# Half of the adaptive-conditioning product handed from TensorE to GpSimd in a two-block transformer kernel

### What is the reference?

```python
cond = jax.nn.silu(c)                     # 1 x 1024
mod = cond @ w_ada[l] + b_ada[l]          # w_ada: 1024 x 6144, 24 MB
sh_m, sc_m, g_m, sh_f, sc_f, g_f = jnp.split(mod[:, None, :], 6, axis=-1)
h = _rms(x, norm_mix[l]) * (1.0 + sc_m) + sh_m
...
x = x + g_m * (mixed @ w_out[l])
h = _rms(x, norm_ffn[l]) * (1.0 + sc_f) + sh_f
x = x + g_f * _moe(h, ...)
```

### What does the change do?

Groups 0, 1, 2 and 6, 7, 8, the three of each layer that stood between the projections, are taken from TensorE. For each, GpSimd multiplies the whole 2 MB group in place by the conditioning vector (per partition and chunk), and halves the eight chunks three times by additions, to one row of 512 numbers per partition. It works on 4096 + 2048 + 1024 + 512 = 7680 elements of each partition. TensorE then sums over the partitions with one matmul per group (`ada_parts`), three in a row, inside the last normalisation of each layer. The ring slot of such a group is free when GpSimd has finished it. The other six groups stay on TensorE where 3, 4, 5 and 9, 10, 11 were. `qk_raw` now lies in the memory of `sc`, which makes room for the new tiles.

```diff
@@ -201,7 +201,6 @@
     const_tiles[True] = place_pack(True, first)
     vec_rows = sb("vec_rows", [P, 2, P], where=first)
     lam_in = sb("lam_in", [P, 4, DEPTH * HEAD], where=first)
-    qk_raw = sb("qk_raw", [P, 8, T], where=first)
     qk = sb("qk", [P, 8, T], where=first)
     bc_qk = sb("bc_qk", [P, 8, T], where=first)
     va = sb("va", [P, NB, 512], where=first)
@@ -209,6 +208,7 @@
     gate = x_in[:, :, :].rearrange("p b d -> p (b d)").rearrange("p (c t) -> p c t", c=KC)
     yT = sb("yT", [P, KC, T], where=first)
     sc = sb("sc", [P, 8, W3], where=first)
+    qk_raw = sc[:, :, :].rearrange("p h n -> p (h n)")[:, 0:8 * T].rearrange("p (c t) -> p c t", c=8)
     sf = sb("sf", [P, 4, W3], where=first)
     zs = sb("zs", [P, 4, W3], where=first)
     ls = sb("ls", [P, 4, W3], where=first)
@@ -219,6 +219,8 @@
     lam = sb("lam", [P, 8], where=first)
     logf = sb("logf", [P, NB, HB], where=first)
     cumq = sb("cumq", [P, NB * HB], where=first)
+    mod_part = sb("mod_part", [P, 3, 512], where=first)
+    pick_row = sb("pick_row", [P, 64], where=first)
     x_stats = sb("x_stats", [P, NB, 2, 6], where=first)
     x_mean = sb("x_mean", [P, NB, 2], where=first)
     x_rstd = sb("x_rstd", [P, NB], where=first)
@@ -335,6 +337,8 @@
     for j in range(2):
         group(f"wo{j}", a["w_out_2"][0], 512 * j, 512 * j + 512)
     place = {name: g for g, (name, _) in enumerate(groups)}
+    POOL_ADA = (0, 1, 2, 6, 7, 8)
+    PE_ADA = (3, 4, 5, 9, 10, 11)
     NG = len(groups)
 
     def slot_view(slot, k, n):
@@ -519,6 +523,7 @@
                 full(mm, tag + "mean")
             if aside:
                 ada(aside)
+                ada_parts()
             bank = take(tag + "var")
             for c in range(KC):
                 if c % 2 == 0:
@@ -602,19 +607,36 @@
         def ada(n):
 
 
-            for g in range(ada.g, ada.g + n):
-                if g == 0:
+            for g in PE_ADA[ada.done:ada.done + n]:
+                if g == PE_ADA[0]:
                     pe.wait_ge(ev("cond"), 1)
                 w = weights(f"ada{g}")
                 for i in range(2):
                     for q in range(4):
                         k = 2 * q + i
                         mm = pe.matmul(psum[32 * q:32 * q + 32, BANKS, :], condT[:, k, 32 - g:64 - g], w[:, k, :],
-                                       start=(g == 0 and i == 0), stop=(g == 11 and i == 1), skip_group_check=True)
+                                       start=(g == PE_ADA[0] and i == 0), stop=(g == PE_ADA[-1] and i == 1),
+                                       skip_group_check=True)
                 mm.then_inc(ev("ada"), 1)
-                slot_last[place[f"ada{g}"]] = (ev("ada"), g + 1)
-            ada.g += n
-        ada.g = 0
+                slot_last[place[f"ada{g}"]] = (ev("ada"), ada.done + 1)
+                ada.done += 1
+        ada.done = 0
+
+        def ada_parts():
+
+            for g in POOL_ADA[3 * ada_parts.l:3 * ada_parts.l + 3]:
+                n = POOL_ADA.index(g)
+                if n == 0:
+                    pe.wait_ge(ev("pick_row"), 1)
+                pe.wait_ge(ev("mod_part"), n + 1)
+                mm = pe.matmul(psum[32 * (n % 3):32 * (n % 3) + 32, BANKS, :], pick_row[:, 32 - g:64 - g],
+                               mod_part[:, n % 3, :], start=False, stop=False, skip_group_check=True)
+            mm.then_inc(ev("parts_used"), 1)
+            ada_parts.l += 1
+        ada_parts.l = 0
+
+        for n, g in enumerate(POOL_ADA):
+            slot_last[place[f"ada{g}"]] = (ev("mod_part"), n + 1)
 
         def turn_head(l, tag, h):
 
@@ -689,7 +711,6 @@
                 tokens(f"{L}bv{b}", w, hT, b, 0, 256 + HB)
             features(f"{L}gb", w, hT, 256 + HB, 2)
             last_of(f"bvfg{l}", f"{L}gb")
-            ada(1)
             w = weights(f"va{l}")
             tokens(f"{L}va0", w, hT, 0, 0, 512)
 
@@ -1293,6 +1312,20 @@
         pool.dma_start(rel_bias[:, :], a["rel_bias_2"]).then_inc(ev("bcast_in"), 16)
         pool.dma_start(w_router[:, :, :], a["w_router_2"][0].rearrange("(k p) n -> p k n", p=P))\
             .then_inc(ev("bcast_in"), 16)
+        pool.wait_ge(ev("cond"), 1)
+        for n, g in enumerate(POOL_ADA):
+            at = place[f"ada{g}"]
+            pool.wait_ge(slot_full[at % RING], 16 * (at // RING + 1))
+            w = slot_view(at % RING, KC, 512)
+            if n >= 3:
+                pool.wait_ge(ev("parts_used"), 1)
+            pool.tensor_tensor(w, w, condT[:, :, 32:33].broadcast_to([P, KC, 512]), ALU.mult)                .then_inc(ev("part_sum"), 1)
+            pool.wait_ge(ev("part_sum"), 3 * n + 1)
+            pool.tensor_tensor(w[:, 0:4, :], w[:, 0:4, :], w[:, 4:8, :], ALU.add).then_inc(ev("part_sum"), 1)
+            pool.wait_ge(ev("part_sum"), 3 * n + 2)
+            pool.tensor_tensor(w[:, 0:2, :], w[:, 0:2, :], w[:, 2:4, :], ALU.add).then_inc(ev("part_sum"), 1)
+            pool.wait_ge(ev("part_sum"), 3 * n + 3)
+            pool.tensor_tensor(mod_part[:, n % 3, :], w[:, 0, :], w[:, 1, :], ALU.add)                .then_inc(ev("mod_part"), 1)
         pool.wait_ge(ev("h_ready"), 4 * (DEPTH + 2))
         pool.dma_start(b_dn[:, :], a["b_dn_2"][0]).then_inc(ev("b_dn_in"), 16)
         for part in range(2):
@@ -1618,6 +1651,8 @@
         ch.after(dve.memset(eps[:, 0:1], LN_EPS), ev("means_set"))
         ch.after(dve.memset(eps[:, 1:2], RMS_EPS), ev("means_set"))
         ch.after(dve.memset(condT[:, :, :], 0.0), ev("means_set"))
+        ch.after(dve.memset(pick_row[:, :], 0.0))
+        ch.after(dve.memset(pick_row[:, 32:33], 1.0), ev("pick_row"))
         for b in range(NB):
             dve.wait_ge(ev(f"x_in{b}"), 16)
             for j in range(2):
@@ -1771,7 +1806,7 @@
             norm(L, True, xT if l == DEPTH - 1 else hT)
 
 
-        dve.wait_ge(ev("ada"), 12)
+        dve.wait_ge(ev("ada"), len(PE_ADA))
         ch.after(dve.tensor_copy(mod_rows[:, :], psum[:, BANKS, :]), ev("mod_rows"))
         ch.free(dve.tensor_tensor(modT[:, :].rearrange("p (g i) -> p i g", i=4),
                                   product(dve, "mod")[:, 0:48].rearrange("p (i g) -> p i g", i=4),
```

### Where does the old version spend its time?

The page is one execution under the profiler, slowest core; times in us unless marked ns, Lnnn a source line. Parts: engine busy times, 40 slices in busy tenths (PEclk is TensorE's granted clock), DMA queues, the critical chain, the costliest instruction groups (busy, mean ns, idle before and its releaser), DMA issues.

```text
span 1694.8 us, 19305 instructions
## 1 busy us (share of the span) xinstructions
PE 1578.6 (93%) x7907; PEld 925.1 (55%) x7907; DVE 394.2 (23%) x889; ACT 298.7 (18%) x584; POOL 19.6 (1%) x40
## 2 busy tenths in 40 slices
PE   7989999998999999979999999999999999999895
PEld 6858787785887778853343434443433333333332
DVE  2442113412444381222111111111111111111101
ACT  1324104323222431030011101110111010010100
POOL 4000000000000000000000000000000000000000
PEclk9999999998999999979999999999999999999997
DMA  9664644546322424639999999999999999999993
GB/s 265 178 228 156 229 169 160 192 145 237 131 100 75 149 100 149 262 132 404 425 428 428 428 429 428 428 429 428 428 428 429 428 428 428 429 428 427 428 428 135
DMA packets 83760, 515.17 MB, mean 304 GB/s; under 512 B 4872, under 2 KB 8248, under 8 KB 59128
## 3 DMA queue, kind: packets, MB, share of 16 engines
q1 hardware_dynamic: 82488, 513.43, 75.1%
q0 software_dynamic: 1184, 0.92, 0.7%
q10 hardware_dynamic: 32, 0.01, 0.0%
HBM read 511.20 MB, written 3.15 MB: 303 GB/s over the span
## 4 chain that ended last, share of the span: by engine, by line
PE 75%; DMA 16%; DVE 4%; ACT 2%; issue 2%; SPq 0%; DVEq 0%; ACTq 0%
PE psum L467 25%; PE psum L1050 19%; PE psum L1122 11%; DMA w_down<-in_w_gu 8%; DMA ring<-in_w_gu 6%; PE psum L1023 4%; DMA ring<-in_w_in 3%; PE psum L476 3%; PE psum L1033 2%; PE psum L1041 2%; PE psum L526 1%; PE psum L507 1%; PE psum L612 1%; PE psum L1110 1%; DVE hidden L2021 1%
## 5 line engine op out<-in xcount | busy, mean ns | idle before, releaser
L467 PE MATMUL psum<-spare,ring 128*128 128x256 f32 x1504 | 336.4, 384 | 4.8 <-ACT spare L1351 4.3
L467 PEld LDWEIGHTS psum<-spare,ring 128*128 128x128 f32 x1504 | 286.9, 192 | 52.9 <-issue 13.0
L1050 PE MATMUL psum<-ring,hg 128*64 128x512 f32 x1024 | 229.6, 596 | 7.6 <-DMA ring<-in_w_gu 7.6
L1050 PE MATMUL psum<-w_down,hg 128*64 128x512 f32 x768 | 172.5, 596 | 7.6 <-DMA w_down<-in_w_gu 7.6
L1050 PEld LDWEIGHTS psum<-ring,hg 128*64 128x64 f32 x1024 | 69.9, 137 | 151.4 <-issue 136.3
L2012 DVE TENSOR_SCALAR gu<-psum 128x512 f32<-128x512 f32 x32 | 22.1, 692 | 520.6 <-PE psum L1050 520.6
L1122 PE MATMUL psum<-ring,hiddenT 128*64 128x512 f32 x512 | 113.4, 595 | 13.9 <-ACT hiddenT L1568 10.9
L1050 PEld LDWEIGHTS psum<-w_down,hg 128*64 128x64 f32 x768 | 52.3, 137 | 119.5 <-issue 104.8
L1122 PE MATMUL psum<-w_down,hiddenT 128*64 128x512 f32 x384 | 88.3, 609 | 12.9 <-issue 7.7
L1122 PEld LDWEIGHTS psum<-ring,hiddenT 128*64 128x64 f32 x512 | 38.0, 137 | 79.0 <-issue 79.0
L1564 ACT ACTIVATE hidden<-gu 128x512 f32<-128x512 f32 x32 | 20.2, 630 | 308.9 <-DVE gu L2012 308.9
(11 more groups left out here) (389 smaller groups left out, 1366.3 us busy)
## 6 DMA issues: line engine op xcount, KB each, us to landing
ring<-in_w_gu SPq DMA_DIRECT2D x64, 2048.0 KB, 25.8
w_down<-in_w_gu SPq DMA_DIRECT2D x48, 2048.0 KB, 26.3
ring<-in_w_dn SPq DMA_DIRECT2D x32, 2048.0 KB, 30.0
ring<-in_w_in SPq DMA_DIRECT2D x24, 2048.0 KB, 9.0
w_down<-in_w_dn SPq DMA_DIRECT2D x24, 2048.0 KB, 29.2
spare<-in_w_gu SPq DMA_DIRECT2D x16, 2048.0 KB, 27.2
ring<-in_w_ada SPq DMA_DIRECT2D x12, 2048.0 KB, 9.2
spare<-in_w_dn SPq DMA_DIRECT2D x8, 2048.0 KB, 31.8
```

The source lines that it names most:

```text
L467: mm = pe.matmul(bank[0:m, c * T:(c + 1) * T], w[:, k, c0 + c * P:c0 + c * P + m], src[:, k, :], start=(i == 0), stop=(i == k_n - 1))
L1050: mm = pe.matmul(psum[half * CAP:(half + 1) * CAP, 4 + part, :], hg[:, k, side, :], w[:, c0:c0 + 512], start=False, stop=(k == KC - 1), sk ...
```

### What were the times without the change?

| | before |
|---|---|
| median of three runs | 1695.86 us |
| the profiled execution: its time, its span | 1696.67 us, 1694.8 us |
| TensorE busy | 1578.6 us (93%) |
| VectorE busy | 394.2 us (23%) |
| ScalarE busy | 298.7 us (18%) |
| GpSimd busy | 19.6 us (1%) |
| mean granted TensorE clock | 0.977 |
| memory traffic in the slices from about 760 us on | 404 to 429 GB/s |
| share of the chain that ended last | PE 75%, DMA 16%, DVE 4%, ACT 2% |

### What did the forecast say?

TensorE, 93% busy, bounds the first block. Four groups at 1.85 us give 7.4 us, two others 0 to 0.2, less 1.8 for partial sums: about 5.6 net; 1 to 2 back for VectorE leaves 1691.5 us, range 1687.5 to 1698.

### What happened to the run time?

The kernel now needs 0.93% more time.

The kernel with the change takes 1711.82 us, the median of four runs (1709.29 to 1713.69), against 1696.42 us for the kernel before (four runs). The ratio is 1.0093, with a 95% interval of 1.0076 to 1.0111: 15.4 us slower, where 1691.5 us had been forecast. The profiled execution after has a span of 1710.2 us.

A forecast was written before the change was run, and what follows sets the result against it.

The forecast's parts named there:

- the allowance for VectorE: Layer 1, products before the logarithm: VectorE may run slower while GpSimd streams through the same memory, 1 to 2 us back.
- TensorE's relief: First block: six groups leave TensorE, two rounds of three matmuls are added; net about 5.6 us gained.
- the two ahead of existing waits: Groups before layer 0's 5.7 us weight wait and layer 1's forget gate logarithm: they give 0 to 0.2 us.
- the partial sums: Last normalisations of each layer: a round of three added matmuls costs 0.9 us, 1.8 us in all.
- GpSimd's speed: Shown by no row; at twice VectorE's time, 7680 elements take about 18 us a group, so no wait expected.
- The other side: Both layers: GpSimd needs over 40 us a group, slots and partial sums stop TensorE, about 1715 us; slower's chance 0.17.
- The stream of expert weights: Expert stage: streams at some 428 GB/s once mixers give back memory, so an earlier start carries through to the end.

The follow-up runs named there:

- all four of the experiments: Against the changed kernel: GpSimd's long instructions left out (1685.94 us), kept in layer 0 alone (1688.48), cut short (1692.61), layer 1's started after the rotation (1702.39).

### Why was the prediction wrong?

The forecast was 1691.5 us, and the kernel takes 1711.82 us, 15.4 us more than the kernel before instead of 4.4 us less (the forecast started from 1695.86 us).

**The main cause.** GpSimd's long instructions block VectorE. While one runs, VectorE's products and additions of two SBUF tensors, and its tensor_scalar instructions on one, do not finish until it has ended, whatever their size: one of 8 numbers per partition took 6.88 us instead of 0.17 us under a GpSimd product of 7.2 us. Two sequences of small VectorE instructions in layer 1 that TensorE waits for, the rotation of queries and keys and the forget gate's logarithm, so made TensorE wait 7.6 and 14.2 us. With GpSimd's products and first two additions left out, and all else of the change in place, the kernel took 1685.94 us, 25.9 us less. With the same arithmetic cut into instructions of 512 elements it took 1692.61 us, and with GpSimd's work moved behind the rotation in layer 1, 1702.39 us.

**The step that failed** was the allowance for VectorE. The forecast said that VectorE may run slower while GpSimd streams through the same memory: "I take 1 to 2 us back for that". It named the right two engines and the right place, the products on the way to the logarithm, but thought of a slowdown by some share. The traces show an exclusive wait for a whole instruction. Measured by the start of the expert stage, the term is 23.8 us (772.33 us, against 748.50 us without the arithmetic): 7.6 us for the rotation, 11.9 us more for the logarithm, 3.0 us in TensorE's work behind these two waits, where TensorE's granted clock was 0.78 from 260 to 270 us and 0.55 from 317 to 323 us, and 2.0 us in layer 0, less 0.8 us won back later. The 2.0 us of layer 0 are no wait for VectorE: the weights that TensorE waits for near 101 us came 0.4 us later, and the 16 matmuls behind them took 10.17 us instead of 8.63 us (granted clock 0.68 and 0.85 from 101 to 111 us). Each kernel was profiled once, so whether GpSimd's work caused these 2.0 us is open.

The Trainium skill, in "SBUF — State Buffer", section "Who interferes with whom", has the blocking as a rule. VectorE and GpSimd share one pair of SBUF ports under an exclusive lock; a VectorE instruction with two SBUF inputs contends for it with a GpSimd instruction that reads SBUF, and so does one in a two-port mode, which tensor_scalar can enter. Whoever issues first has the pair for the whole instruction, and "the other **fully blocks** (not throttle)". The trace agrees for both kinds, with 5.12 us for 0.69 us (two SBUF inputs) and 4.82 us for 0.23 us (tensor_scalar), and so it does for a VectorE instruction with at most one SBUF input outside those modes, which by the section does not contend: the product with one input from PSUM took 0.69 us beside GpSimd's 7.03 us.

**TensorE's relief was right in sum, in part by luck.** Four of the six groups were to give 1.85 us each, the two ahead of existing waits nothing, and the partial sums to cost 1.8 us: 5.6 us net, 2.8 us in each layer. Without GpSimd's long instructions the expert stage starts 5.6 us earlier (748.50 for 754.07 us), and the partial sums took 0.85 us twice. The two waits that TensorE had there anyway grew as was argued, for the weights in layer 0 from 5.7 to 7.1 us and for the logarithm in layer 1 from 0.2 to 2.3 us. But layer 0 gave 4.2 us (the matmuls for the rotated queries and keys of layer 1 start at 250.73 for 254.94 us), and the rest, layer 1 above all, 1.4 us. Behind the wait for weights 16 matmuls took 8.63 us for 9.77 us, and behind the wait for the logarithm TensorE's granted clock was 0.96 from 290 to 330 us for 1.00 before. The forecast had no term for the clock, and the two differences nearly cancel. That run took 10.5 us less than the kernel before: besides the 5.6 us, its profile shows 3.4 us less waiting at the very end, which the forecast did not foresee, and the rest lies within the spread of the runs.

**GpSimd's speed was right.** It was put at about 18 us a group, twice VectorE's time, and a group took 15.4 to 16.8 us: 1.7 ns an element for the product with a broadcast factor, 2.2 ns for an addition (4.51 us for 2048). The Trainium skill, in "GPSIMD Engine Reference", section "4.1 Engine selection", puts elementwise work with two inputs at about twice VectorE's time; the additions here, beside VectorE's 1.15 ns an element, come to 1.9 times.

**The other side was named with nearly the right time and the wrong cause.** About 1715 us was to come if GpSimd needed more than 40 us a group, so that slots and partial sums stopped TensorE. It needed less than half of that, though its groups did not start together near 93 us, as that sum had it, but at 57.3, 106.6 and 123.3 us. The partial sums were ready at 140 and 325 us for a use at 200 and 408 us. The slots did not matter either. One of them held up a load: layer 0's second group gave its slot back at 123.37 us and the next load into it was issued at 123.41 us, some 1.4 us after its turn, but no wait for those weights is in the trace. And when layer 1's first group started behind the rotation and held its slot 6 us longer, the kernel was 9.4 us faster.

**The stream of expert weights** was to carry any shift of its start through to the end, and did: the expert stage started 18.3 us later and the matmuls that add up the last expert's output 18.8 us later (1690.44 for 1671.63 us). The 3.4 us less at the very end make that the 15.4 us measured.

### What carries over to other kernels?

Work on an idle GpSimd is not free for VectorE: look at what VectorE does beside it, and whether those instructions read only SBUF and stand on the way to something that the bounding engine waits for. The length of GpSimd's single instruction, more than the amount of its work, sets the price, since each such VectorE instruction waits for one of them; cut it into short instructions (here 19.2 us back for 17.2 us more of GpSimd time), or let it run beside VectorE instructions that read PSUM. A sequence of tiny VectorE instructions can pay dearly though its busy time looks negligible: the ten from 290.37 us on took 15.7 us together, for 3.7 us in the kernel before.

### What did the runs show of the hardware that was not expected?

- VectorE and GpSimd take turns while both have such instructions: in the kernel after, VectorE's 4.82, 4.63 and 2.46 us (from 290.37 us on) each end 0.03 to 0.15 us after a GpSimd instruction does.
- It works the other way too. In layer 0 a VectorE product that ran on after GpSimd's 7.04 us kept GpSimd's next addition at 5.95 us for 4.51 us.
- The row maxima (`TENSOR_REDUCE`) and the reciprocal, which read SBUF alone, were not held up: 0.69 and 1.22 us at 134.39 and 135.11 us, under GpSimd's 130.45 to 136.40 us, and 0.25 us at 290.08 us. So the theory of the experiments was too wide: what waited were products and additions of two SBUF tensors and tensor_scalar, not every instruction that reads only SBUF.
- TensorE waits 13.8 us before the last transposes in the kernel before, and 10.4 us in the kernel after and in all four of the experiments, with nothing that the profile shows as the releaser. What these five have in common is TensorE's changed program (7823 matmul records for 7907, and as many weight loads fewer). One more thing goes with it: the queue that carries instructions moves one 0.02 MB transfer during the wait in each of the five (in the kernel after near 1692.8 us), and two in the kernel before, near 1674.0 and 1677.4 us, 3.4 us apart. So the longer wait is perhaps one more fetch of code in the loop for extra experts that stands there; no run was made to test it. The 3.4 us are part of the change's measured time.
